# DeltaNet steps behind every k step of the projection in the jobs q 0 to v 0

**Trace summary.** How to read it: one execution, slowest core, us unless ns; L and a number is a source line. 1 busy time by engine, 2 the same in 40 slices (tenths; PEclk the granted TensorE clock), 3 DMA queues, 4 the chain that set the end, 5 groups by cost and what they waited for, 6 DMA issues and landing times.

```text
span 1625.4 us, 20530 instructions
## 1 busy us (share of the span) xinstructions
PE 1592.6 (98%) x7955; PEld 1327.0 (82%) x7955; DVE 883.1 (54%) x1326; ACT 578.5 (36%) x838; POOL 648.7 (40%) x477
## 2 busy tenths in 40 slices
PE   7999999999999999999999999999999999999998
PEld 4888888888888888888788887788888888878886
DVE  5322222454536353566554148756666565878886
ACT  4422221123222243333222134444444444444445
POOL 3334322312131223224324347987788888000111
PEclk9999999999999999999999999999999999999999
DMA  5232332121213042335367031422234433686575
GB/s 171 66 94 88 115 97 61 43 69 39 69 38 81 27 125 71 99 113 154 122 209 269 14 110 35 135 91 91 91 98 122 124 108 94 232 306 218 195 263 183
DMA packets 204172, 192.24 MB, mean 118 GB/s; under 512 B 23364, under 2 KB 156972, under 8 KB 204076
## 3 DMA queue, kind: packets, MB, share of 16 engines
q1 hardware_dynamic: 203856, 190.85, 37.8%
q10 hardware_dynamic: 220, 0.09, 0.0%
HBM read 142.57 MB, written 48.33 MB: 117 GB/s over the span
## 4 chain that ended last, share of the span: by engine, by line
PE 91%; DVE 4%; DMA 2%; issue 1%; POOL 1%; SPq 1%; ACT 0%; DVEq 0%; ACTq 0%
PE acc L562 37%; PE acc L2469 12%; PE bank_ab L1408 7%; PE bank_ab L2469 6%; PE acc L2479 6%; PE att_ps L2469 5%; PE att_ps L2479 3%; PE bank_ab L2479 3%; PE acc L1843 3%; PE att_ps L1483 2%; PE bank_ab L1843 1%; PE att_ps L1843 1%; PE att_ps L1465 1%; DVE u_t_full L1799 1%; PE att_ps L1476 1%
## 5 line engine op out<-in xcount | busy, mean ns | idle before, releaser
L562 PE MATMUL acc<-xh,w_high 128*128 128x512 f32 x832 | 276.9, 409 | 0.6 <-POOL xl L1732 0.6
L562 PE MATMUL acc<-xl,w_high 128*128 128x512 f32 x832 | 262.1, 392 | 0.0
L562 PE MATMUL acc<-xh,w_low 128*128 128x512 f32 x832 | 261.1, 390 | 0.0
L973 POOL TENSOR_TENSOR w_low<-w_raw,w_high 128x1024 fp32r<-128x1024 f32 x49 | 117.4, 2395 | 346.8 <-ACT w_high L1055 346.8
L562 PEld LDWEIGHTS acc<-xh,w_low 128*128 128x128 f32 x832 | 156.5, 188 | 34.2
L562 PEld LDWEIGHTS acc<-xl,w_high 128*128 128x128 f32 x832 | 156.6, 188 | 33.9
L562 PEld LDWEIGHTS acc<-xh,w_high 128*128 128x128 f32 x832 | 147.2, 189 | 27.0 <-issue 3.8
L1146 ACT ACTIVATE sc<-sc,mx 128x128 f32<-128x128 f32 (+1 forms) x96 | 35.5, 441 | 173.4 <-DVE mx L1352 173.4
L1246 DVE SCALAR_TENSOR_TENSOR cs<-acc,prm,cs 128x1023 f32<-128x1023 f32 (+2 forms) x36 | 46.1, 1281 | 77.0 <-ACT cs L1073 76.2
L2245 POOL TENSOR_TENSOR f_h<-f_h,f_fw 128x512 f32<-128x512 f32 x8 | 10.9, 1368 | 175.1 <-ACT f_junk L2168 175.1
L2479 PE MATMUL acc<-f_w_high,f_gh 128*128 128x512 f32 x176 | 69.6, 395 | 3.5 <-DVE f_gl L2333 3.5
(11 more groups left out here) (386 smaller groups left out, 3828.1 us busy)
## 6 DMA issues: line engine op xcount, KB each, us to landing
w_raw<-in_w_in_dram SPq DMA_DIRECT2D x51, 512.0 KB, 4.6
f_raw<-glu_d SPq DMA_DIRECT2D x66, 256.0 KB, 3.1
f_raw<-in_w_down_dram SPq DMA_DIRECT2D x55, 256.0 KB, 4.0
w_raw<-in_w_up_dram SPq DMA_DIRECT2D x24, 512.0 KB, 5.2
glu_d<-u_free_high SPq DMA_DIRECT2D x22, 512.0 KB, 4.6
u_raw_even<-in_w_up_dram SPq DMA_DIRECT2D x20, 512.0 KB, 4.7
f_raw<-gsum_d SPq DMA_DIRECT2D x33, 256.0 KB, 3.5
conv_d<-so SPq DMA_DIRECT2D x16, 512.0 KB, 3.0
```

The costliest lines, as they stand in the source:

```text
L562: mm = nc.tensor.matmul(out[:, lo:hi], w, xx[:, lo:hi], start=first and j == 0, stop=last and j == 2)
L973: g.tensor_tensor(wl[:, n % 2], raw[:, n % 2], wh[:, n % 2].bitcast(F32), ALU.subtract).then_inc(s_wlo, 1)
```

**Timings so far.**

- median of 3 runs: 1625.77 us (1624.47 to 1627.68)
- profiled execution, its own time: 1627.18 us
- span of the profiled execution: 1625.4 us
- TensorE matmul busy: 1592.6 us (98%)
- VectorE busy: 883.1 us (54%)
- ScalarE busy: 578.5 us (36%)
- GpSimd busy: 648.7 us (40%)
- TensorE share of the chain that ended last: 91%
- granted TensorE clock: 0.997 of full

**Computes.**

```
proj = xn @ w_in
aq, ak, av, dqkv, dbeta, da, dz, gate_a, gate_b = split(proj)
A: three groups of dilated window attention on aq, ak, av, combined by their denominators
B: dq, dk, dv = silu(causal_dwconv(dqkv)), dq and dk L2-normalised; gated delta rule in chunks:
    M = strict(kb @ kc^T) * decay;  A = I + M
    u, w = triangular_solve(A, [vb, kb * exp(gc)])
    v_new = u - w @ S
    o     = qd @ S + qk @ v_new
    S     = S * gl + kd^T @ v_new
y = sigmoid(gate_a) * (o_a @ w_pa) + sigmoid(gate_b) * (o_b @ w_pb);  h = x + y @ w_o
h + conv_glu_ffn(rms_norm(h)), then a final rms_norm
```

**Change tried.** In jobs with 4 + 3 * NH < n < 10 + 3 * NH, which is 16 < n < 22 (q 0, q 1, k 0, k 1, v 0), a DeltaNet step, or a rest, is taken behind each of the 8 k steps and not behind four of them. The list of steps and their order are the same.

```diff
@@ mixer_schedule
             items += combine.pop(slot, [])
-            if n > 1 + 3 * NH and dn and (placed if beside else k % 2 == 1):
+            if n > 1 + 3 * NH and dn and (placed if beside else k % 2 == 1 or 4 + 3 * NH < n < 10 + 3 * NH):
                 if dn[0][0] == "rest":
                     dn.pop(0)
                 else:
```

**Forecast.** The prediction took TensorE, 98% busy, to bound the kernel, so only waits could change. New waits of +5 and +9 us less 3 us of late waits gave about +11 us: 1637 us, range 1628 to 1646.

**After the run.** New time over old: 1.0106, so slower.

The kernel took 1643.97 us (median of 4 runs, 1643.35 to 1645.56), the kernel before 1626.72 us beside it (4 runs, 1624.47 to 1629.85). The ratio is 1.0106, 95% interval 1.0094 to 1.0118: slower by 17.25 us. The forecast was 1637 us, 1628 to 1646.

What follows compares the result with a forecast made beforehand.

Steps and rivals of the forecast that it cites:

- The work of TensorE and the number of its matmuls stay: DeltaNet steps moved to q 0 to v 0: matmuls and their number unchanged, no gain from work, only waits can change.
- P4, the step that needs the inverse, waits 5 us in chunk 0: Chunk 0: TensorE stands before P4 at about 243.4 us, the inverse is spread until 248.4 us; a new 5 us wait.
- 3 to 6 us of waits around each of the next two solves: Next two chunks: VectorE empties no banks while solving, and P5 follows kkD after 2.7 us; 3 to 6 us each.
- Late waits vanish, at most 3 us: Late gate jobs: a step behind an "ob" waits 2.3 us for its bank; 3 us gain allowed in all.
- the sum, +5, +9, -3: P4's wait in chunk 0, waits of the next two chunks, less the late waits: about +11 us.
- The rival of a fixed price per dense step: Dense jobs: each dense step costs time regardless of the inversion; without it 1638 us or more, with 16 steps 1640 to 1641.

**Why the prediction was right in direction and range, and 7 us low.**

The main cause: with a DeltaNet step behind every k step from q 0 to v 0, the steps come faster than the inversion of the 16x16 blocks can be made beside them. Between 230 and 345 us TensorE, which never stood still there before, is idle 11.9 us, and runs at half clock behind its two longest waits (3.2 and 3.7 us), which costs 4.5 us more. With the inversion left out (no load of the blocks, no solve, no store and load of the inverse) the same dense order took 1630.1 us in place of 1644.0; the old order took 1626.7 us with it or without. So 13.9 of the 17.25 us are the inversion in the dense order.

The steps of the prediction, one by one:

- The work of TensorE and the number of its matmuls stay, so only waits can change. The first half is right: 7955 matmuls in both. TensorE's busy time grew by 4.3 us all the same. The granted clock explains about 1 us of that (5.3 us of clock lost over the span before, 6.4 us after); the rest has no cause in the profile.
- P4, the step that needs the inverse, waits 5 us in chunk 0. Right in place, too large: it waited 3.2 us for GpSimd's spread. TensorE came to it at 244.3 us, not 243.4, and the spread ended 1 us earlier than before.
- 3 to 6 us of waits around each of the next two solves, 9 in all. Right in size: 11.9 - 3.2 = 8.7 us. The first took 5.5 us (1.2 for the masked blocks, 3.7 for a bank that P6, a later step of the chunk, had filled and VectorE had not yet emptied, 0.6 before the next chunk's first step), the second 3.2 us. Of the two reasons given, the first, that VectorE empties no banks while it solves, holds for the 3.7 us: with the DMA trips left out and the solve kept, 3.1 us of them stayed. The second, that the step which needs the masked blocks follows too soon, is 2.4 us (1.2 in each chunk). The solve's own part is smaller than the 8.7 us suggest: without any inversion the stretch was still idle 4.5 us. Part of the 3.7 us is something the prediction did not name: one product of the solve took 2.08 us, against 0.28 us in chunk 0, while GpSimd worked beside it. As an estimate from these two rows the wait would else have been 1.8 us shorter; no run tests it.
- Late waits vanish, at most 3 us. Too small: the idle 4.1 us from 700 to 880 us went, and with it 1.7 us of clock lost behind one of them (2.3 us long), 5.8 us in all.
- The step that failed is the sum, +5, +9, -3, which prices a wait by its length. Two terms were not in it. At the waits of 3.2 and 3.7 us the granted clock went down to 0.50 (1.2 of 2.4 GHz), which cost 2.8 and 1.7 us beyond the idle time. And 2.8 us of idle time came in the attention phase, where no step had become denser. That the forecast still lay in its range is in part luck: P4's wait was put 1.8 us too long, the gain from late waits 2.8 us too small, and the two missing terms are 7.1 us.

The measured terms are 3.2 + 8.7 + 4.5 + 2.6 - 5.8 = 13.2 us (2.6 being 2.8 less the 0.2 us of before), of a span 16.2 us longer. Outside these stretches, in the head before 230 us and behind 880 us, idle time was 1.4 us more (12.8 and 17.2 us against 12.1 and 16.5) and lost clock 2.3 us less (1.3 against 3.6 us, by a fall near 1434 us that the changed kernel's execution did not have). So 12.3 of the 16.2 us are accounted for, and 3.9 us are not. Matmul ends are modelled, so that waits of a few tenths of a us between matmuls would not show as idle; that this is the rest was not tested.

On the clock the Trainium skill, "TensorE: Matmul & The Clock Gate", section "What's actually happening", says that the slow level is the default and that activity releases it. The trace agrees as far as it goes: idle for 3.2 and 3.7 us, then 0.50, then 1.00 again under steady work; where the inversion was left out and no wait passed 1.2 us, the clock stayed at 1.00 in this stretch.

Where the idle time in the attention phase comes from is only in part shown. A DeltaNet chunk has 15 steps and an attention unit 3 stages, and one of each is placed together, so the number of DeltaNet steps taken before attention begins decides which step stands beside which stage. In the old order one step taken earlier in v 1 made 1635.7 us and 8.4 us of idle time there, two made 1634.5 us and 6.3 us of idle time, against 1626.4 us and 0.2 us. The trace of the first shows such a wait: VectorE, which takes its items in order, stood idle for DeltaNet's masked blocks while attention's mask and maximum, on which TensorE then waited, lay behind them. In the dense kernels it is not settled: the changed kernel has 2.8 us, going back to the old pairing with 18 extra steps left 2.0 us there and won no time (1643.8 us), and leaving the inversion out left 0.9 us. How the loss divides between the DMA trips and VectorE's solve also stays open: without the trips alone the median fell by 2.4 us, the idle time and lost clock in the dense stretch by 5.8.

The rival of a fixed price per dense step, by banks that aren't emptied in time, is out: without the inversion all 20 dense steps together cost 3.3 us, and with 16 of them in place of 20 the kernel took 1648.3 us (ratio 1.0103 to 1.0153), no less than with all and more than the 1640 to 1641 us that such a price gives.

**What to carry to other kernels.**

When work is moved into a gap of a full engine, ask how fast its side chain (DMA out and in, a solve on another engine, a spread on a third) can follow, from the row that starts it to the row that needs it, and compare that with the time the new order leaves; and look at what an in-order engine has ahead of the eviction that the full engine waits for. A wait of TensorE can cost more than its length: each of the seven waits of 3 us or more between 230 and 880 us in these nine profiles was followed by 1.7 or 3.4 us of lost clock. Where two streams are placed together in a fixed rhythm, moving one by a single place changes the pairing in every period: after such a change look at the waits of all the later stages, not only where the diff acts.

**What the runs showed of the hardware that I had not expected.**

- The granted clock fell to half at single waits: after 3.2 us of idleness to 0.58, 0.50, 0.50 and 0.71 in the four windows of 2 us from 246 us on, after 3.7 us to 0.76, 0.50 and 0.89.
- The length of a wait went with the fall, but not strictly. In the nine profiles, behind TensorE's first matmul, all 13 waits of 2.7 to 4.2 us were followed by a fall of the clock, 7 of the 15 waits of 2.2 to 2.6 us, and none of those of 1.5 to 1.6 us. A wait of 2.2 to 2.3 us for the same tile (u_t_low, between 1004 and 1030 us) is in all nine; behind it the clock fell in three of them (at 1006 to 1022 us) and not in the other six.
- A fall also came without a wait: at 44 to 50 us in four of the nine profiles, where TensorE had been busy without a gap since 24 us. Each of these seven falls cost about 1.7 us. Differences of 2 or 3 us between kernels can be that alone.
- A VectorE product of 32x72 elements with both inputs in SBUF took 2.08 us beside a GpSimd operation of 2.40 us, and 0.28 us without one; one of 32x98 took 2.30 us beside one of 2.35 us.
- Eight small DMAs issued one after another on one queue took 3.6 us to issue, more than the 1.45 us in which the last one landed, as the SyncE timeline of the changed kernel shows:

```profile
263.71 3.59 SPq L817 DMA_DIRECT2D m_d<-d_WT  x8
268.33 0.31 SPq L823 DMA_DIRECT2D m<-m_d  x1
```
